# A ring of 22 weight slots, and 2 MB transfers for experts of a mixture-of-experts block

## The edit

The ring has 22 slots. The eleventh pair lies at 206.75 KB of each partition, in memory that `dynamic_dma_scratch_size=1024` leaves to the kernel; the small tiles move below it. Slots 4 and 5 are in the new pair and are loaded between the dense rounds of stage C, whose loop is unrolled; the later first fills keep their places with numbers two higher.

From slot 48 (quad 2) to the last quad's gate and up, two slots are filled by one transfer of 2 MB, whose rows are 16 KB: all of one expert's gate, or up, or down. Gate and up of an expert may then lie in pairs that are not neighbours, so the matmul reads them through one access pattern over the whole ring. Down rows are taken as `(p k)`, so in quads 2 to 6 the 256 hidden columns are read with a step of two. A wide expert's matmuls wait once, for both transfers, and give their slots back at their end. Some semaphores of small tables are merged.

```diff
EPS = 1e-6
 DENSE_RAW, DENSE_PARTS = 4, 2
-RING = 20
+DMA_SCRATCH = 1024
+RING = 22
 CAP = 32
 QUAD = 4
+WIDE = 2
 LOWEST = -3.0e38
...
         raw = at("raw", 96, [P, DENSE_RAW, PIECE])
         xe = at("xe", 80, [P, KT, QUAD, CAP])
-        pair = [at(f"pair{i}", kb, [P, 2, PIECE]) for i, kb in enumerate((48, 136, 152, 168, 120, 104, 16, 88, 64, 32))]
+        pair_kb = (48, 136, 206.75, 152, 168, 120, 104, 16, 88, 64, 32)
+        pair = [at(f"pair{i}", kb, [P, 2, PIECE]) for i, kb in enumerate(pair_kb)]
+        ring_kb = min(pair_kb)
+        ring_row = int((max(pair_kb) + 16 - ring_kb) * KB) // 4
+        ring = at("ring", ring_kb, [P, ring_row])
         slot = [pair[q // 2][:, q % 2, :] for q in range(RING)]
         out_rows = [at(f"out_rows{b}", kb, [P, COLS]) for b, kb in enumerate((184, 186, 194.5, 196.5))]
...
         fold = at("fold", 204.5, [P, CAP])
         gf_rows = at("gf_rows", 204.75, [KT, P])
-        gfin = at("gfin", 16, [P, D])
+        gfin = at("gfin", 96, [P, D])
         y_out = at("y_out", 64, [P, TT, D])
         sq2 = at("sq2", 32, [P, TT, D])
...
         xT_f = at("xT_f", 88, [P, KT, P])
         f_gu = at("f_gu", 144, [P, 2, KT, FF])
-        f_dn = at("f_dn", 96, [P, 2, D])
+        f_dn = at("f_dn", 104, [P, 2, D])
         f_s = at("f_s", 186, [P, FF])
         f_hid = at("f_hid", 184, [P, FF])
...
         qT = at("qT", 198, [P, T // CHUNK, 2, CHUNK])
         kT = at("kT", 200, [P, T])
-        prob = [at(f"prob{b}", 202.5 + 2 * b, [P, 4, P]) for b in range(2)]
+        prob = [at(f"prob{b}", 208 + 2 * b, [P, 4, P]) for b in range(2)]
         gP = at("gP", 199, [P, KT])
         wr = at("wr", 194.5, [P, KT, NR])
-        small_at = [206.5]
+        small_at = [205.25]
         def small(name, shape, dt=F32):
...
             t = at(name, small_at[0], shape, dt)
             small_at[0] += (n + 31) // 32 * 32 / KB
+            assert small_at[0] <= 206.75, name
             return t
...
             return n % PIECES >= 4 * QUAD
+        def is_wide(n):
+
+            return WIDE * PIECES <= n < (PIECES * LAST + 4 * QUAD)
+
         def arrived(n):
-            return sum(16 if m >= 4 * QUAD else 32 for m in range(n % RING, n + 1, RING))
+            return sum((16 - 16 * (m % 2) if is_wide(m) else 16) if m >= 4 * QUAD else 32
+                       for m in range(n % RING, n + 1, RING))
+
+        def ring_at(kb):
+
+            return int((kb - ring_kb) * KB) // 4
+
+        def gate_up_homes(qd, j):
+
+            return sorted(pair_kb[(gate_up_at(qd, j, k4) % RING) // 2] for k4 in (0, 2))
         def gu_count(qd, j, k4):
...
         wu_v = a["w_e_up"][0].rearrange("e (p k) f -> e p k f", p=P)
         wd_v = a["w_e_down"][0].rearrange("e (k p) d -> e p k d", p=P)
+        wd_wide_v = a["w_e_down"][0].rearrange("e (p k) d -> e p k d", p=P)
         def wide(row):
...
                 qd, m = divmod(n, PIECES)
                 dst = slot[n % RING]
-                if is_down(n):
+                if is_wide(n):
+                    if n % 2:
+                        return
+                    home = (n % RING) // 2
+                    if is_down(n):
+                        to = bass.AP(ring, ring_at(pair_kb[home]), [[ring_row, P], [D, 2], [1, D]])
+                        sp.dma_start(to, wd_wide_v[QUAD * qd + (m - 4 * QUAD) // 2, :, :, :]).then_inc(slot_in[n % RING], 16)
+                    else:
+                        src = (wg_v, wu_v)[gate_up_homes(qd, m // 4).index(pair_kb[home])]
+                        to = bass.AP(ring, ring_at(pair_kb[home]), [[ring_row, P], [FF, KT], [1, FF]])
+                        sp.dma_start(to, src[QUAD * qd + m // 4, :, :, :]).then_inc(slot_in[n % RING], 16)
+                elif is_down(n):
                     u, v = divmod(m - 4 * QUAD, QUAD if qd < LAST else 2)
                     if qd < LAST:
...
                                      w[QUAD * qd + j, :, 4 * k4:4 * k4 + 4, :]).then_inc(slot_in[n % RING], 16)
-            with sp.Fori(1, NC) as n:
+            for n in range(1, NC):
                 load_c(n)
+                if n < NC - 1:
+                    load_slot(3 + n)
             load_slot(0)
             load_slot(1)
...
                     sp.dma_start(br[:, 0:NG], wide(a["b_router_group"])).then_inc(br_in, 16)
                     sp.dma_start(br[:, LG:NR], wide(a["b_router_expert"])).then_inc(br_in, 16)
-                load_slot(2 * n)
-                load_slot(2 * n + 1)
-            load_slot(9)
-
-            for k, n in enumerate((15, 10, 11, 8)):
+                load_slot(2 * n if n == 1 else 2 * n + 2)
+                load_slot(2 * n + 1 if n == 1 else 2 * n + 3)
+            load_slot(11)
+
+            for k, n in enumerate((17, 12, 13, 10)):
                 if k == 3:
                     await_used(sp, DENSE - 3)
-                    load_slot(16)
-                    load_slot(17)
+                    load_slot(18)
+                    load_slot(19)
                 sp.wait_ge(lo_made, DENSE_RAW + DENSE - ROUND + k + 1)
                 load_slot(n)
             await_used(sp, DENSE - 2)
-            load_slot(12)
-            load_slot(13)
+            load_slot(14)
+            load_slot(15)
             await_used(sp, DENSE - 1)
-            for n in (14, 18, 19):
+            for n in (16, 20, 21):
                 load_slot(n)
             for n in range(RING, PIECES * NQ):
-                qd, m = divmod(n - RING, PIECES)
-                if is_down(n - RING):
-                    if m - 4 * QUAD < QUAD:
+                if is_wide(n) and n % 2:
+                    continue
+                gone = n + 1 - RING if is_wide(n) else n - RING
+                qd, m = divmod(gone, PIECES)
+                if is_down(gone):
+                    if m - 4 * QUAD < QUAD and not is_wide(gone):
                         sp.wait_ge(d_used, qd + 1)
                     else:
                         sp.wait_ge(d_full, NC * qd + NC)
                 else:
-                    sp.wait_ge(gu_used, 4 * QUAD * qd + m + 1)
+                    sp.wait_ge(gu_used, 4 * QUAD * qd + (m // 4 * 4 + 4 if is_wide(gone) else m + 1))
                 load_slot(n)
...
                     pe.wait_ge(xe_by_act, 8 * (qd - 1) + 4 * h + 4)
                 n = gate_up_at(qd, j, 2 * h)
-                pe.wait_ge(slot_in[n % RING], arrived(n))
-                pe.wait_ge(slot_in[(n + 1) % RING], arrived(n + 1))
+                if is_wide(n):
+                    if h == 0:
+                        pe.wait_ge(slot_in[n % RING], arrived(n))
+                        pe.wait_ge(slot_in[(n + 2) % RING], arrived(n + 2))
+                else:
+                    pe.wait_ge(slot_in[n % RING], arrived(n))
+                    pe.wait_ge(slot_in[(n + 1) % RING], arrived(n + 1))
                 w = pair[n % RING // 2][:].rearrange("p u (k f) -> p u k f", f=FF)
                 for i in range(8):
                     c = i % 4
-                    mm = pe.matmul(gu_bank(qd, j)[c * CAP:(c + 1) * CAP, :], xe[:, 8 * h + i, j, :], w[:, :, i, :],
+                    mm = pe.matmul(gu_bank(qd, j)[c * CAP:(c + 1) * CAP, :], xe[:, 8 * h + i, j, :],
+                                   wide_columns(qd, j, 8 * h + i) if is_wide(n) else w[:, :, i, :],
                                    start=h == 0 and i < 4, stop=h == 1 and i >= 4)
-                mm.then_inc(gu_used, 2)
+                if is_wide(n):
+                    if h == 1:
+                        mm.then_inc(gu_used, 4)
+                else:
+                    mm.then_inc(gu_used, 2)
+
+            def wide_columns(qd, j, kt):
+
+
+                low, high = (ring_at(kb) for kb in gate_up_homes(qd, j))
+                inner = [[1, FF]] if qd == LAST else [[1, 2], [2, P]]
+                return bass.AP(ring, low + kt * FF, [[ring_row, P], [high - low, 2], *inner])
             def fold_parts(qd, j):
...
                 for e in range(QUAD):
-                    if qd == LAST:
+                    if is_wide(down_at(qd, 0, 0)):
+                        n = down_at(qd, 0, 0) + 2 * e
+                        w = bass.AP(ring, ring_at(pair_kb[n % RING // 2]) + f * D + b * COLS, [[ring_row, P], [1, COLS]])
+                    elif qd == LAST:
                         w = slot[down_at(qd, f, b) % RING][:, e * COLS:(e + 1) * COLS]
                     else:
...
                     for e in range(QUAD):
                         n = down_at(qd, f, e)
-                        pe.wait_ge(slot_in[n % RING], arrived(n))
+                        if not is_wide(n):
+                            pe.wait_ge(slot_in[n % RING], arrived(n))
+                        elif f == 0:
+                            pe.wait_ge(slot_in[(n + e) % RING], arrived(n + e))
                     for b in range(NC):
                         if f == 0 and qd:
...
     from concourse.bass_utils import run_bass_kernel_spmd as _run
-    nc = _bacc.Bacc("TRN2", target_bir_lowering=False, num_devices=1)
```

(22 more changed lines are left out.)

## What the kernel has to compute

```python
def hierarchical_moe(xn, ...):
    t = xn.reshape(b * s, d)                                  # 256 tokens x 2048
    group_prob = softmax(t @ w_router_group + b_router_group)          # 4 groups
    g_val, g_idx = top_k(group_prob, 1)
    exp_logits = (t @ w_router_expert + b_router_expert)               # 8 experts in each
    e_val, e_idx = top_k(exp_logits of group g_idx, 2)
    e_w = softmax(e_val) * g_val
    combine = sum over the two of e_w * one_hot(g_idx * 8 + e_idx, 32)
    for grp in range(4):
        hid = silu(einsum('nd,edf->nef', t, w_e_gate[sl])) * einsum('nd,edf->nef', t, w_e_up[sl])
        out = out + einsum('nef,efd->nd', hid * combine[:, sl, None], w_e_down[sl])
    return out

def reference(x, ...):                                        # x (1, 256, 2048) float32
    xn = rms_norm(x, norm_mix_g)
    proj = xn @ w_in + b_in                                   # 2048 -> 3584: q, k, v, u, v_sgu
    y_a = sliding_window_sink_attention(q, k, v, attn_sinks)
    y_b = chunked_spatial_gating(gelu(u), gelu(v_sgu), norm_v_g, w_spatial, b_spatial)
    g_a, g_b = split(sigmoid(xn @ w_gate + b_gate))
    h = x + (g_a * (y_a @ w_branch_a) + g_b * (y_b @ w_branch_b)) @ w_out
    h = h + hierarchical_moe(rms_norm(h, norm_ffn_g), ...)
    return rms_norm(h, norm_final_g)
```

## Where the time went without the edit

| | before |
|---|---|
| time, median of 3 runs | 1014.6 us (1014.58 to 1018.17) |
| the three executions timed | 1018.17, 1014.58, 1014.60 us |
| span of the profiled execution, first to last instruction | 1014.1 us |
| TensorE matmul busy | 955.1 us, 94% |
| weight loads busy (beside the matmuls) | 669.1 us, 66% |
| VectorE busy | 394.5 us, 39% |
| ScalarE busy | 330.2 us, 33% |
| moved by DMA | 310.15 MB, mean 306 GB/s |
| mean granted TensorE clock | 0.977 |
| chain that ended last | PE 71%, DMA 12%, SyncE's queue 12% |

### Profiler output for the unedited kernel

How to read it: one execution, slowest core, us unless ns; L and a number is a source line. 1 busy time by engine, 2 the same in 40 slices (tenths; PEclk the granted TensorE clock), 3 DMA queues, 4 the chain that set the end, 5 groups by cost and what they waited for, 6 DMA issues and landing times.

```text
span 1014.1 us, 12911 instructions
## 1 busy us (share of the span) xinstructions
PE 955.1 (94%) x5140; PEld 669.1 (66%) x5140; DVE 394.5 (39%) x542; ACT 330.2 (33%) x477; POOL 2.7 (0%) x14
## 2 busy tenths in 40 slices
PE   8999999999999999999999999999999797978984
PEld 7888888788888888888888555737373542626331
DVE  5746666575545555566444212020202020110204
ACT  5435545753343343344445111121111110111123
POOL 1000000000000000000000000000000000000000
PEclk9999999999999999999999989999999898999988
DMA  9765445558665665665879999999999999999995
GB/s 322 259 191 200 158 161 193 176 177 273 216 206 188 208 205 187 224 246 206 310 276 370 394 420 397 422 419 421 422 422 420 422 421 420 421 421 421 421 401 198
DMA packets 93233, 310.15 MB, mean 306 GB/s; under 512 B 11464, under 2 KB 12544, under 8 KB 71424
## 3 DMA queue, kind: packets, MB, share of 16 engines
q1 hardware_dynamic: 93184, 309.45, 80.4%
HBM read 307.33 MB, written 2.10 MB: 305 GB/s over the span
## 4 chain that ended last, share of the span: by engine, by line
PE 71%; DMA 12%; SPq 12%; ACT 2%; issue 1%; DVE 1%; DVEq 0%; ACTq 0%
PE bank L1441 15%; PE bank L1443 15%; PE bank L1442 15%; SPq L455 12%; DMA pair<-in_w_e_up 10%; PE bank L1771 6%; PE bank L1839 4%; PE bank L1884 3%; PE bank L1790 3%; PE bank L1779 1%; PE bank L1753 1%; DMA pair<-in_w_e_down 1%; PE bank L1831 1%; PE bank L1511 1%; PE bank L1519 1%
## 5 line engine op out<-in xcount | busy, mean ns | idle before, releaser
L927 DVE TENSOR_TENSOR wlo<-raw,whi 128x2048 fp32r<-128x2048 f32 x91 | 208.4, 2291 | 194.4 <-ACT whi L557 194.2
L557 ACT ACTIVATE whi<-raw 128x2048 fp32r<-128x2048 f32 x91 | 174.4, 1917 | 249.8 <-PE bank L1443 245.4
L1441 PE MATMUL bank<-whi,actT_hi 128*128 128x512 f32 x576 | 227.1, 394 | 0.6 <-DVE wlo L927 0.5
L1443 PE MATMUL bank<-wlo,actT_hi 128*128 128x512 f32 x576 | 224.4, 390 | 0.0
L1442 PE MATMUL bank<-whi,actT_lo 128*128 128x512 f32 x576 | 224.3, 389 | 0.0
L1771 PE MATMUL bank<-pair,xe 128*32 128x512 f32 x896 | 117.8, 660 | 24.8 <-DMA pair<-in_w_e_up 24.6
L1441 PEld LDWEIGHTS bank<-whi,actT_hi 128*128 128x128 f32 x576 | 108.1, 188 | 25.4 <-issue 1.4
L1443 PEld LDWEIGHTS bank<-wlo,actT_hi 128*128 128x128 f32 x576 | 108.1, 188 | 22.8
L1442 PEld LDWEIGHTS bank<-whi,actT_lo 128*128 128x128 f32 x576 | 108.2, 188 | 21.6
L1839 PEld LDWEIGHTS bank<-sel,resid 128*128 128x128 f32 x448 | 98.8, 311 | 7.7 <-issue 6.5
L1839 PE MATMUL bank<-sel,resid 128*128 128x128 f32 x448 | 101.1, 384 | 1.0 <-DVE sel L1282 1.0
(11 more groups left out here) (233 smaller groups left out, 707.6 us busy)
## 6 DMA issues: line engine op xcount, KB each, us to landing
pair<-in_w_e_down SPq DMA_DIRECT2D x64, 1024.0 KB, 26.0
pair<-in_w_e_gate SPq DMA_DIRECT2D x56, 1024.0 KB, 26.5
pair<-in_w_e_up SPq DMA_DIRECT2D x56, 1024.0 KB, 26.1
raw<-in_w_gate SPq DMA_DIRECT2D x64, 512.0 KB, 4.5
raw<-in_w_in SPq DMA_DIRECT2D x56, 512.0 KB, 4.9
raw<-in_w_out SPq DMA_DIRECT2D x32, 512.0 KB, 4.8
raw<-in_w_branch_a SPq DMA_DIRECT2D x16, 512.0 KB, 4.5
raw<-in_w_branch_b SPq DMA_DIRECT2D x16, 512.0 KB, 4.6
```

What stands on the lines that cost most here:

```text
L557: return act.activation(whi[slot][:], src, ACT.Copy)
L927: dve.tensor_tensor(wlo[s][:], raw[:, k, :], whi[s][:], ALU.subtract).then_inc(lo_made, 1)
L1441: pe.matmul(o, x_hi, w_hi, start=start, stop=False)
L1443: return pe.matmul(o, x_hi, w_lo, start=False, stop=stop)
```

## Measured

The edit saved 0.84% of the run time.

| | before | after |
|---|---|---|
| time, median | 1014.59 us (4 runs) | 1007.14 us (4 runs, 1006.49 to 1007.82) |
| ratio after to before | | 0.9916, 95% interval 0.9902 to 0.9929 |
| span of the profiled execution | 1014.1 us | 1006.1 us |
| that execution's own time | 1014.58 to 1018.17 us, one of three | 1007.82 us |
| matmul busy | 955.1 us | 958.7 us |

By the medians the kernel is faster by 7.45 us, 0.7%. The ratio is that of the means; one of the four executions before took 1018.17 us, so it gives a little more, 0.84% or 8.5 us. The spans of the two profiled executions differ by 8.0 us. All medians in this document are of fast executions, and those over 1% longer than the others of their kernel are left out.

What follows compares the result with a forecast made beforehand. From about 530 us on the kernel was taken to be bound by its stream of expert weights; 1014.6 - 5.0 - 1.7 + 2.5 = 1010.4 us, with 1004 to 1016 us in 8 of 10 cases.

Steps and rivals of the forecast that it cites:

- the three outcomes named: Whole kernel: faster by over 0.5% at chance 0.42, within 0.5% at 0.45, slower by over 0.5% at 0.13.
- The head start of two slots: Dense stages: 2 MB of the first quad fetched in free room, so the stream ends 5.0 us earlier.
- The faster stream: Expert weight stream: 2 MB transfers halve the completions, 0.5% of about 340 us, 1.7 us; nothing more from 16 KB rows.
- The tail: After the last landing: 5.5 us more work behind it, down-product stalls of 1.44, 1.27, 0.3 us removed, net 2.5 us lost.
- The way to a slower kernel: Gate and up, quads 2 to 6: two-word column step streams half as slow again, +43 us, 1057 us; slower chance 0.13.
- Queue depth: Slot refills: each a slot or more later, but 26 us from issue to landing queues about ten slots; nothing runs dry.

## Looking back

### Why the prediction was right in its direction and too small in its size

The forecast was 1010.4 us, the measured time 1007.14: inside the range of 1004 to 1016, but the gain is 7.45 us by the medians and 8.5 by the ratio, and not 4.2, and the likeliest of the three outcomes named, within 0.5%, did not come.

The gain has two causes of about equal size. Two more slots let the idle dense stages fetch 2.1 MB, 5.0 us of stream, and rows of 16 KB instead of 8 KB raised the stream from 421 to 427 GB/s, 4.7 us. The last expert's later start in the tail gave 1.5 us back. That makes 8.2 us, where the two profiled executions differ by 8.0. The forecast had 5.0, 1.7 and 2.5 for the three.

**The head start of two slots, forecast at 5.0 us: right.** The dense stages had idle DMA time, 215 GB/s in 350:450 where the engines reach 421 later, and the changed kernel moves 226 there. With the two slots alone and the old transfers the kernel took 1010.46 us against 1015.89, 5.4 us less. That it comes so near to 5.0 is in part luck: its profiled execution missed a gap in the stream near 620 us, worth 1.4 us, that the kernel before and the changed kernel have, and lost about 1.2 us in the tail at the lower clock.

**The faster stream, forecast at 1.7 us: the step that failed.** I put the saving on the halved number of completions, at 0.5% of some 340 us, and put the rows of 16 KB at nothing without giving a reason. It was the other way round. Transfers of 2 MB with rows of 8 KB kept 421 GB/s and took 1012.21 us against 1015.89, 1.75 us more than the two slots alone. Transfers of 1 MB with rows of 16 KB, with all the completions back, ran at 427 GB/s and took 1007.56 us against 1016.1. The long rows without the two slots took 1010.62 us against 1016.1, 5.5 us less by the medians and 4.9 by the ratio. From 421 to 427 GB/s on the 142.6 MB of the wide transfers is 338.7 - 334.0 = 4.7 us, and the landing of the last gate and up agrees: 9.7 us earlier, of which 5.0 are the slots'. These 3.0 us more than forecast are the main cause of the miss.

The trace of the kernel before already had this number. Its last down weights come in rows of 2 KB, and while they stream the windows view has:

```profile
800.00:900.00 100.00, 90.89 (x541) 49.35 (x533) 17.36 (x32) 15.40 (x39) 0.00 (x0) 0.96 1.01 421
984.00:994.00 10.00, 8.06 (x47) 2.24 (x48) 2.74 (x5) 4.01 (x8) 0.00 (x0) 1.00 1.05 387
```

Each of the 16 engines needs 2048 x 16 / 387 = 84.7 ns for a row of 2 KB and 8192 x 16 / 421 = 311.3 ns for one of 8 KB. Four short rows are 338.7 ns, 27.4 more for three rows more. If a row has a fixed price and the rest goes by its bytes, the price is 9.1 ns, and 8 KB take 302.2 ns. A row of 16 KB is then estimated at 9.1 + 604.4 = 613.5 ns, or 427.3 GB/s, and 427 was measured. I had not asked for the rate of that stretch alone. The recorded durations of the packets, 314 ns for 8 KB and some 617 for 16 KB, give 11 to 12 ns instead, so the size of the price is known to a few ns only, and what inside the engines takes it no run shows.

The Trainium skill, page "DMA: Bandwidth & Descriptors", section "Why small descriptors are slow (HBM only)", names a price of this kind, a fixed overhead of about 3 cycles for each packet. By the 850 MHz of its section "Where 436 GB/s comes from" that is an estimate of 3.5 ns; the rates here give 9.1 ns a row, so the kind agrees and the measured size decides.

**The tail, forecast to give back 2.5 us: right in kind, measured 1.5 us.** The last expert's two halves and the two gain spreads now lie behind one landing, and the down products no longer wait for weights. The forecast had 5.5 us more between that landing and the first down product; it was 3.5 (9.40 us in the changed kernel, 5.95 before). One half of an expert was priced at 3.5 us, its time in the kernel before, but there TensorE ran at the lower clock after a stall (3.46 us for 16 matmuls). In the changed kernel the last expert comes without a stall, and each half takes 1.92 us. That saves 3.1 us. Against this the last expert began only 1.3 us after its landing and not at once, as the third expert had come after a stall of 2.46 us and ran at the lower clock, 3.64 us for each half:

```profile
958.94 3.64 PE L1812 MATMUL bank<-ring,xe 128*32 128x512 f32 x16 [2.46 <-DMA ring<-in_w_e_up]
...
969.88 1.92 PE L1812 MATMUL bank<-ring,xe 128*32 128x512 f32 x16
971.73 2.04 PE L1912 MATMUL bank<-gf_rows,ident 16*128 16x128 f32 x16
973.71 1.92 PE L1812 MATMUL bank<-ring,xe 128*32 128x512 f32 x16
...
978.00 4.48 PE L1846 MATMUL bank<-pair,hid 128*32 128x512 f32 x24 [0.57 <-DVE hid L1380]
```

The stalls of the down products went as forecast, 3.0 us in all, but from the first down product to the end only 1.9 us were won. The first 24 down products took 4.48 us, with a granted clock of 0.66 in 978:983, where 16 and 8 of them took 1.92 and 1.06 us in the kernel before. So 3.5 less 1.9 is the price, with rounding 1.5 us. With the last quad's gate and up in 1 MB transfers again, the down products began 2.8 us earlier and the time was the same within the interval, 1008.29 us against 1015.89 (ratio 0.9920, and 0.9916 for the full change), since the stream ended 1.7 us later in that execution. No gain was measured in this way.

**The way to a slower kernel, a word step of two in the columns: right that it costs, wrong by a factor of ten in size.** The chain that ended last, in quads 2 and 3 (start us, us, what), first of the kernel before:

```profile
678.66 3.62 PE bank L1771 x32
...
684.03 3.62 PE bank L1771 x32
```

of the changed kernel:

```profile
684.56 3.78 PE bank L1812 x32
...
739.62 3.74 PE bank L1812 x32
```

and of the kernel with 2 MB transfers and 8 KB rows, whose columns have no step:

```profile
679.41 3.61 PE bank L1813 x32
684.78 3.61 PE bank L1813 x32
```

The forecast named this as the way to a slower kernel, at half as slow again. The step costs some 0.15 us in 3.6, about 4%, not 50%. It is about 0.6 us a quad, and lies in TensorE time that waits for the stream anyway: the changed kernel is at 427 to 428 GB/s from 700 to 900 us. The forecast also priced a quad's gate and up twice too high, at 8 x 3.5 = 28 us, as 3.5 us is the time of 16 matmuls at the lower clock. At the higher one the four experts take 4 x 3.6 = 14.4 us, and half of that more would have been 7.2 us a quad, hardly over its 5.5 us of idle time.

**Queue depth: nearly right.** The forecast was that the stream would not run dry though each refill comes a slot or more later. With the wide transfers in a ring of only 20 slots it held 426 to 427 GB/s from 600 us on. The changed kernel, though, shows 413 GB/s in 650:680 where that run shows 428 and the kernel before 422, some 1 us of stream. The dip is at 665:670, with 360 GB/s, after 18.6 us without a refill, which ended at 662.99. The kernel before had its refill at 662.89 too and shows 416 GB/s there, so the time of the refill alone does not explain it. Why was not settled.

### What to carry to other kernels

Where a kernel is bound by its weight stream, price the stream per row: take two row lengths that the trace already has, solve for the fixed price of a row and the rate beyond it, and read off what longer rows give; here some 9 ns a row made 1.4% between rows of 8 and 16 KB. Merging transfers that already queue back to back gave nothing of its own, and memory for more slots paid by the bytes that it let the idle stages fetch, at the rate of the bound stage. Price a matmul in a tail at the clock that it will have after the change, and not at that of the row that you read: the same 16 matmuls took 1.92 or 3.64 us here.

### What was not expected of the hardware

Transfers of 64 rows to partitions 0 to 63 and 64 to 127 in turn streamed at 219 GB/s, though both were always queued; the whole kernel took 1312.5 us. The same bytes in the same number of transfers, over even and odd partitions, streamed at 427 GB/s. The DMA share (busy share of the 16 engines) was 1.01 in both, so "busy" DMA engines say nothing about such a loss: look at GB/s.

```profile
800.00:900.00 100.00, 52.18 (x266) 26.52 (x266) 8.69 (x16) 7.41 (x19) 0.00 (x0) 0.74 1.01 219
```

The Trainium skill, page "SBUF — State Buffer", section "Door 1: The DMA port swizzle (why `[64,N]` ≈ `[32,N]`)", says that partitions 0 to 63 reach only 8 of 16 ports, with about 218 GB/s as the limit. The trace agrees, at 219. Its section "Can I just issue two DMAs to hit both halves?" has it that only one transfer over all 128 partitions hits all 16 ports; the run whose transfers took 64 even or 64 odd partitions each streamed at the full 427 GB/s, so a transfer need not take all 128, and the measurement decides.

A few microseconds of lower clock in the first quad went with a gap in the stream some 25 us later. At a granted clock of 0.76 in 586:600 the first quad's down products freed their slots 3 us later than at 1.00. All five profiled executions with 0.76 there show 393 to 405 GB/s in 610:640, where the two at 1.00 that streamed at full rate, of the two slots alone and of the wide transfers alone, show 421 and 424. In the kernel before the gap is at 620:625, with 316 GB/s, and worth 1.4 us. The link is seen in every trace, but was not tested by a run of its own.
